# RWKV-7, GLA and stick-breaking block on one Trainium2 core: x transposed by tile, last RWKV unit reordered, output gain multiplied in early

## The chip, the core and the metric

The kernel runs on one core of a Trainium2 chip. The metric is the device time of one execution in microseconds. The kernel before has three timed executions: 1438.63, 1442.71 and 1443.05 us, so a median of 1442.71 us. One more execution was profiled.

## The reference, cut to what matters

One layer (DEPTH = 1) on 1024 frames of width 1024, in float32:

```
h    = rmsnorm(x, pre_mix_g)
proj = h @ w_in                                  # [1024 x 3216]
o_sb  = stick-breaking attention, 6 heads of 64
o_rw  = RWKV-7 time mix, 6 heads of 64: token shift, delta-rule state over time,
        group norm, bonus, and a gate  sigmoid(gd) @ g_up
o_gla = gated linear attention, 4 heads
x = x + rmsnorm(concat(o_sb, o_rw, o_gla) @ w_out, post_mix_g)
h = rmsnorm(x, pre_ffn_g)
x = x + rmsnorm(square(relu(h @ w_ff1)) @ w_ff2, post_ffn_g)
```

`rmsnorm(y, g)` is `y * rsqrt(mean(y*y) + 1e-6) * g`. In the change the first rmsnorm's transposes, the end of the RWKV part and the last rmsnorm are touched.

## The kernel before, in words

Five engines run their own instruction streams, written out by hand and joined by semaphores: TensorE (PE), VectorE (DVE), ScalarE (ACT), GpSimd (POOL) and SyncE (SP, which issues most DMAs). Nothing is planned at run time: each engine's order is the order in the code. The program has three stages, each a block that all engines leave together: `front` (projection and RWKV), `heads` (stick-breaking attention and GLA), `back` (output projection, MLP, last norm).

Full float32 products are made from float32r pairs: each operand is split into a high and a low part, and a product is three matmuls, low*high, high*high, high*low (line 1267 in `front`, 2618 and 2627 in `back`). ACT makes the high part by a rounding copy; DVE (for h) or POOL (for weights) makes the low part by subtracting.

**Start of `front`.** SP loads four tiles of x (128 frames each). For each tile ACT squares it and takes a root, and DVE scales it (line 800, semaphore `scaled`). PE first waits for all parameter rows (`loaded`), turns them into columns (line 1235; DVE copies the result to `col`), and waits for all four scaled tiles. Then for each of 8 column groups g it transposes the four tiles' pieces of that group into a PSUM bank (line 1248, 4 transposes each, `turned`). ACT (`take_high`, line 532, which needs `col`) and DVE (`take_low`, line 810, `hlow`) make the high and low part of h from that bank. There are four banks, so group g waits for `hlow` of group g-4. Only then does the first weight block (n = 0, 24 matmuls in the order low*high, high*high, high*low for each k) begin; its third matmul needs POOL's low part of the weights (line 484, four instructions a block). SP's loads of the next four x tiles wait for the eighth `turned`, and SP's load of weight block 3 stands behind them.

**The projection as filler.** The projection of all 1024 frames is two halves of 26 blocks of 24 matmuls. PE's code takes them from a generator, three matmuls (one step) at a time. After the first ten blocks the rest is spread through the RWKV units' work by the table `FILL` (line 163): `fill(i, label)` places as many steps in unit i at that label as the table says. `AT_LABEL` sums the steps up to a label; ACT and DVE use it in `serve` to take finished blocks at the fitting places. `t3` of the last unit holds 99, that is, all that is left.

**The RWKV units.** There are four units of 256 frames (`UN = 4`, `LAST = 3`). A unit ends in `scan`: four steps in which PE multiplies the state (`scan_step`), DVE scales the sum into the next state (line 1033), PE makes the output of the step before, and a step of filler follows (`s0` to `s2`). Then DVE adds the two parts of y (line 1161). For the last unit the following stands behind that: `centre` (lines 1001 to 1005), ACT's square, `variance` (1009, 1012), ACT's root, `normed` (1017), PE's `norm` (six transposes, line 1355), ACT's `affine` (line 659, three instructions), PE's `gate` (six matmuls, line 1361), DVE's `gated` (1021 to 1025), SP's store. PE has the filler of `t1` and `t2` ahead of `norm`, nothing between `norm` and `gate`, and `t3` behind `gate`.

**The early operands of `heads`.** ACT also splits the first attention pair's keys and queries of `heads` in the last unit (`split_early`, lines 670 and 671, `early_high`), just behind its copies of y. DVE makes their low parts in four instructions (lines 1216 and 1220), after the last unit's core: `early_key(0)` behind `centre`, `early_query(0)` behind `variance`, `early_key(1)` and `early_query(1)` behind `normed`.

**The end of `back`.** The second MLP product gives the rows in tiles of 128 frames. The last four tiles j have a left half `LO` (c21) and a right half `HI` (c22) of 512 columns. `finish_second(j)` on DVE: line 2523 takes the left half's mean square, line 2476 (in `tile_sum`) adds PE's last product into c22, ACT squares that sum (line 2234) into the left half of a scratch tile `junk`, line 2528 joins both halves' mean squares, ACT takes the root, line 2530 its reciprocal. Then for each half:

```
for dh, ds in enumerate((LO, HI)):
    dve.scalar_tensor_tensor(rows_out[t][:, ds], rows_out[t][:, ds], s0, postF[:, ds], ALU.mult, ALU.mult)   # L2534
    dve.tensor_tensor(rows_out[t][:, ds], rows_out[t][:, ds], slots[unit_slot(u)][:, ds], ALU.add)           # L2537
```

`postF` is the gain, `slots` the residual. SP stores each half when its sum is there (line 2043) and at the end waits for all stores.

Of the kernel before, what the change touches and what calls it, by code (L numbers as in the profile page):

```python
# [127 lines left out]
def front(nc, con, args, proj, mixed, levels_d, early_pair, left):  # L128
# [27 lines left out]
    for h in range(NH):  # L156
# [34 lines left out]
    with ExitStack() as st:  # L191
# [309 lines left out]
        def _(act):  # L501
# [285 lines left out]
            act.preload_act_table_set(EXP_LN)  # L787
            serve(LAST, "t3")

        @block.vector  # L790
        def _(dve):
# [262 lines left out]

            def core(i):
# [97 lines left out]
                scan_step(i, 1)  # L1153
                serve(i, "s1")
                scan_step(i, 2)
                serve(i, "s2")
                scan_step(i, 3)
                for h in range(2):
                    dve.wait_ge(s("y1"), i * 2 + h + 1)
                    dve.wait_ge(s("m_y2"), i + 1)  # L1160
                    dve.tensor_tensor(Y[:, :, CH[h]], Y[:, :, CH[h]], blocks6(Y2[h]), ALU.add).then_inc(s("y"), 1)
# [52 lines left out]
            def early_key(h):  # L1214
                dve.wait_ge(s("early_high"), 2 * h + 1)
                dve.tensor_tensor(e.kS[h][C:P, 0:USED], e.kd[h][C:P, 0:USED], e.kS[h][C:P, 0:USED].bitcast(F32), ALU.subtract)

            def early_query(h):
                dve.wait_ge(s("early_high"), 2 * h + 2)
                dve.tensor_tensor(e.qL[h][:], e.qd[h][:], e.qH[h][:].bitcast(F32), ALU.subtract)  # L1220

            centre(LAST)
            early_key(0)
            variance(LAST)
            early_query(0)
            normed(LAST)
            early_key(1)
# [4 lines left out]
        def _(pe):  # L1232
            pe.wait_ge(s("loaded"), 16 * len(PARAMS))
            pe.wait_ge(s("filled"), 1)
            pe.transpose(S[0][:, 0:P], rows, ident[:]).then_inc(s("col_mm"), 1)

            def projection_steps():

                for n in range(NBL):
                    half, at, wd, mu = BLOCKS[n]  # L1240
                    b = n % 2
                    if n == 0:
                        pe.wait_ge(s("scaled"), XH)
                        for g in range(KB):
                            if g >= 4:
                                pe.wait_ge(s("hlow"), g - 3)
                            for q in range(XH):
                                m = pe.transpose(turn_bank(g)[:, q * P:(q + 1) * P], xt[:, q, g * P:(g + 1) * P],
                                                 ident[:])
                            m.then_inc(s("turned"), 1)  # L1250
                            yield
# [9 lines left out]
                    for at_, (k, q) in enumerate(passes):  # L1261
                        if n % HALF_BLOCKS == 0 and q == 0:
                            pe.wait_ge(s("hlow"), half * KB + k + 1)
                        if q == 2 and k == 0:
                            pe.wait_ge(s(f"w_low{b}"), n // 2 + 1)
# [2380 lines left out]
```

## Time and profile before

| | |
|---|---|
| timed executions | 1438.63, 1442.71, 1443.05 us |
| profiled execution, its own time | 1436.79 us |
| its span, first to last instruction | 1435.1 us |
| PE busy | 1358.9 us, 95% |
| DVE busy | 871.1 us, 61% |
| ACT busy | 676.8 us, 47% |
| POOL busy | 324.5 us, 23% |
| moved by DMA | 201.07 MB, mean 140 GB/s |
| mean granted TensorE clock | 0.984 of full |

In a timeline the first number is the start in us from the start of the span, the second the duration in us, and the bracket holds the idle time of that engine before the row and what ended it.

### The profile page before, as it was taken

How to read it: one execution, taken by the hardware profiler on the slowest of the kernel's cores; microseconds unless marked ns; L12 is line 12 of the kernel's file. 1: busy time of each engine (PE TensorE's matmuls, PEld its weight loads, DVE VectorE, ACT ScalarE, POOL GpSimd, SP SyncE). 2: the span in 40 equal slices, each digit the busy share in tenths (PEclk: the TensorE clock that was granted, in tenths of full speed). 3: DMA queues.
4: the chain of work that ended last, by engine and by line, in shares of the span. 5: the costliest groups of instructions: out<-in, count | busy, mean ns of one | idle time of the engine just before them, and what ended most of it. 6: DMA issues, size and time to landing. Idle time of an engine off the chain costs nothing. (4 is left out here: it accounts for less than half of the span.)

```text
span 1435.1 us, 27696 instructions
## 1 busy us (share of the span) xinstructions
PE 1358.9 (95%) x11020; PEld 1063.8 (74%) x11020; DVE 871.1 (61%) x1347; ACT 676.8 (47%) x1249; POOL 324.5 (23%) x434
## 2 busy tenths in 40 slices
PE   6999989999999899898999889999999999999997
PEld 5877767777777566555677678888887788888886
DVE  6244261575752465667365787776665656669865
ACT  5533241352423387878354645445443434345541
POOL 6675544542432042435101300000000000000000
PEclk9999999999999799999999999999999999999999
DMA  6555333533225330404242254445444865787952
GB/s 204 145 156 150 103 82 89 149 85 84 62 75 125 122 75 3 90 2 137 89 156 103 81 165 159 142 147 158 157 136 147 279 194 179 257 269 252 305 188 103
DMA packets 191546, 201.07 MB, mean 140 GB/s; under 512 B 36669, under 2 KB 127994, under 8 KB 191418
## 3 DMA queue, kind: packets, MB, share of 16 engines
q1 hardware_dynamic: 145132, 169.47, 37.5%
q10 hardware_dynamic: 46286, 29.84, 7.5%
q8 instruction: 88, 1.44, 0.4%
q14 instruction: 40, 0.33, 0.1%
HBM read 145.06 MB, written 54.20 MB: 139 GB/s over the span
## 5 line engine op out<-in xcount | busy, mean ns | idle before, releaser
L484 POOL TENSOR_TENSOR fr_wL<-fr_raw,fr_wH 128x256 fp32r<-128x256 f32 (+1 forms) x208 | 164.2, 821 | 76.6 <-PE fr_ps_F L1267 54.2
L1267 PE MATMUL fr_ps_F<-fr_hL,fr_wH 128*128 128x512 f32 (+1 forms) x416 | 167.9, 404 | 2.8 <-DVE fr_hL L804 2.4
L1267 PE MATMUL fr_ps_F<-fr_hH,fr_wH 128*128 128x512 f32 (+1 forms) x416 | 166.6, 400 | 0.0
L1267 PE MATMUL fr_ps_F<-fr_hH,fr_wL 128*128 128x512 f32 (+1 forms) x416 | 113.4, 402 | 0.0
L1267 PEld LDWEIGHTS fr_ps_F<-fr_hL,fr_wH 128*128 128x128 f32 (+1 forms) x416 | 76.6, 184 | 22.9 <-issue 3.1
L2618 PE MATMUL all_ps_b<-ro_hH,ro_slot 128*128 128x512 f32 x272 | 88.4, 391 | 3.0 <-ACT pl_p L2120 1.5
L1267 PEld LDWEIGHTS fr_ps_F<-fr_hH,fr_wL 128*128 128x128 f32 (+1 forms) x416 | 76.2, 187 | 20.0 <-issue 3.2
L1267 PEld LDWEIGHTS fr_ps_F<-fr_hH,fr_wH 128*128 128x128 f32 (+1 forms) x416 | 76.8, 185 | 18.8 <-issue 2.3
L478 POOL CAST fr_wH<-fr_raw 128x1024 fp32r<-128x1024 f32 (+1 forms) x42 | 48.5, 1155 | 160.3 <-PE fr_ps_F L1267 140.0
L2627 PE MATMUL all_ps_b<-ro_hH 128*128 128x512 f32 x312 | 75.9, 389 | 0.0
L2627 PE MATMUL all_ps_b<-ro_y 128*128 128x512 f32 x300 | 72.7, 389 | 0.5 <-DVE ro_y L2454 0.5
L2627 PE MATMUL all_ps_b<-ro_w1A 128*128 128x512 f32 x300 | 72.8, 390 | 0.0
L2627 PE MATMUL all_ps_b<-ro_xt 128*128 128x512 f32 x300 | 72.5, 389 | 0.0
L3310 POOL COPY sb_E<-sb_row 1x512 f32<-1x512 f32 (+8 forms) x72 | 41.8, 581 | 116.3 <-ACT sb_row L3360 62.5
L3442 DVE SCALAR_TENSOR_TENSOR sb_E<-sb_E,all_ps_b 128x512 f32<-128x512 f32 (+8 forms) x84 | 41.2, 495 | 44.2 <-ACT sb_E L3345 43.7
L2627 PEld LDWEIGHTS all_ps_b<-ro_hH 128*128 128x128 f32 x312 | 58.6, 188 | 12.2
L2138 ACT ACTIVATE pl_hL<-pl_hL 128x512 f32<-128x512 f32 x48 | 30.4, 633 | 76.5 <-DVE pl_hL L2408 58.8
L2627 PEld LDWEIGHTS all_ps_b<-ro_y 128*128 128x128 f32 x300 | 56.2, 188 | 12.5 <-DVE ro_y L2454 0.9
L2627 PEld LDWEIGHTS all_ps_b<-ro_w1A 128*128 128x128 f32 x300 | 56.6, 189 | 11.9
L2627 PEld LDWEIGHTS all_ps_b<-ro_xt 128*128 128x128 f32 x300 | 56.3, 188 | 11.7
L2618 PEld LDWEIGHTS all_ps_b<-ro_hH,ro_slot 128*128 128x128 f32 x272 | 51.1, 188 | 14.6 <-issue 3.0
L553 ACT ACTIVATE fr_stage<-fr_ps_F 128x512 f32<-128x512 f32 (+1 forms) x32 | 19.1, 597 | 88.5 <-PE fr_ps_F L1267 75.9
(480 smaller groups left out, 3154.9 us busy)
## 6 DMA issues: line engine op xcount, KB each, us to landing
pl_slot<-in_w_ff SPq DMA_DIRECT2D x88, 256.0 KB, 4.4
pl_slot<-second_operands SPq DMA_DIRECT2D x75, 256.0 KB, 3.7
fr_raw<-in_w_in ACTq DMA_DIRECT2D x37, 512.0 KB, 4.2
second_operands<-pl_hL SPq DMA_DIRECT2D x64, 256.0 KB, 2.0
pl_hT<-in_w_ff SPq DMA_DIRECT2D x44, 256.0 KB, 4.5
projected<-fr_stage ACTq DMA_DIRECT2D x39, 256.0 KB, 4.4
pl_hT<-second_operands SPq DMA_DIRECT2D x37, 256.0 KB, 3.8
pl_xt<-in_w_ff SPq DMA_DIRECT2D x16, 512.0 KB, 5.6
```

Of the source, the lines that this page charges most:

```text
L478: pool.tensor_copy(wH[b][:, :, 0:wd], raw[b][:, :, 0:wd]).then_inc(s(f"w_high{b}"), 1)
L484: m = pool.tensor_tensor(wL[b][:, k:k + 2, 0:wd], raw[b][:, k:k + 2, 0:wd], wH[b][:, k:k + 2, 0:wd].bitcast(F32), ALU.subtract)
L553: act.activation(stage[b][0:wd, :], F[b][0:wd, :], ACT.Copy, scale=C ** -0.5 if at < SB_K else 1.0).then_inc(s(f"taken{b}"), 1)
L1267: m = pe.matmul(F[b][0:wd, :], w[b][:, k, 0:wd], a[:, k, :], start=(at_ == 0), stop=(at_ == len(passes) - 1))
L2138: act.activation(quads[quad], quads[quad], ACT.Relu).then_inc(rect_half, 1)
L2618: m = pe.matmul(bank[:], w[:, k, :], a[:, k, :], start=(begins and k == 0 and n == 0), stop=(k == QB - 1 and n == 2), skip_group_check=True)
L2627: m = pe.matmul(bank[:], a[:, 0, ts], w[:, 1, :], start=(begins and n == 0), stop=(ends and n == 2), skip_group_check=True)
L3310: pool.tensor_copy(SP[u % 4][0:1, known:HALF], row[(u - 2) % 4][0:1, known:HALF]).then_inc(s("placed"), 1)
L3442: dve.scalar_tensor_tensor(part(SP[u % 4], u), part(E[u % 4], u), CAP, part(Z[u % NZ], u), ALU.min, ALU.max).then_inc(s("sp"), 1)
```

## The change

It does four things.

1. **Transposes of x by tile.** PE no longer waits for all four scaled tiles. For each tile it waits for that tile alone and transposes its pieces of groups 0 to 3. The parameter rows are turned behind the first tile's. Groups 4 to 7 are transposed inside block n = 0, ahead of the first matmul of k = 0, 1, 2 and 3, each behind the wait for `hlow` of group k.
2. **A filler label `n2`.** In the last unit two steps (six matmuls) of filler stand between `norm` and `gate`; `t3` keeps the rest.
3. **Early differences.** DVE makes `early_key(0)`, `early_query(0)` and `early_key(1)` behind the last unit's scan steps 1, 2 and 3; only `early_query(1)` stays behind `normed`.
4. **Gain ahead of the root.** In `finish_second` c21 is multiplied by the gain in place ahead of the last sum, c22 by the gain into the right half of `junk` while ACT squares; then one instruction for each half multiplies by the root and adds the residual.

```diff
-            "t1": (19, 2, 2, 3), "tb": (1, 1, 1, 0), "t2": (12, 2, 2, 7), "t3": (8, 2, 2, 99)}
+            "t1": (19, 2, 2, 3), "tb": (1, 1, 1, 0), "t2": (12, 2, 2, 7), "n2": (0, 0, 0, 2), "t3": (8, 2, 2, 99)}
...
             act.preload_act_table_set(EXP_LN)
+            serve(LAST, "n2")
             serve(LAST, "t3")
...
                 scan_step(i, 1)
+                if i == LAST:
+                    early_key(0)
                 serve(i, "s1")
                 scan_step(i, 2)
+                if i == LAST:
+                    early_query(0)
                 serve(i, "s2")
                 scan_step(i, 3)
+                if i == LAST:
+                    early_key(1)
...
             centre(LAST)
-            early_key(0)
             variance(LAST)
-            early_query(0)
             normed(LAST)
-            early_key(1)
             early_query(1)
             gated(LAST)
...
-            pe.wait_ge(s("loaded"), 16 * len(PARAMS))
             pe.wait_ge(s("filled"), 1)
-            pe.transpose(S[0][:, 0:P], rows, ident[:]).then_inc(s("col_mm"), 1)
+
+            def turn_x(q, g):
+                return pe.transpose(turn_bank(g)[:, q * P:(q + 1) * P], xt[:, q, g * P:(g + 1) * P], ident[:])
...
                     if n == 0:
-                        pe.wait_ge(s("scaled"), XH)
-                        for g in range(KB):
-                            if g >= 4:
-                                pe.wait_ge(s("hlow"), g - 3)
-                            for q in range(XH):
-                                m = pe.transpose(turn_bank(g)[:, q * P:(q + 1) * P], xt[:, q, g * P:(g + 1) * P],
-                                                 ident[:])
-                            m.then_inc(s("turned"), 1)
-                            yield
+                        for q in range(XH):
+                            pe.wait_ge(s("scaled"), q + 1)
+                            if q == 1:
+                                pe.wait_ge(s("loaded"), 16 * len(PARAMS))
+                                pe.transpose(S[0][:, 0:P], rows, ident[:]).then_inc(s("col_mm"), 1)
+                            for g in range(4):
+                                m = turn_x(q, g)
+                                if q == XH - 1:
+                                    m.then_inc(s("turned"), 1)
...
+                        if n == 0 and q == 0 and k < 4:
+                            for r_ in range(XH):
+                                m = turn_x(r_, k + 4)
+                            m.then_inc(s("turned"), 1)
+                            yield
+                            yield
...
             norm(LAST)
+            fill(LAST, "n2")
             gate(LAST)
...
                 dve.tensor_scalar(s1, s1, 1.0 / D, EPS, ALU.mult, ALU.add).then_inc(fmean, 1)
+                dve.tensor_tensor(c21[j], c21[j], postF[:, LO], ALU.mult).then_inc(c21_gained, 1)
                 dve.wait_ge(m1_added, j + 1)
                 tile_sum(j, 25 + j, c22[j], c22[j], bankB[j][:], ALU.add, c22_made)
+                dve.wait_ge(fsq, 8)
+                dve.wait_ge(c22_made, j + 1)
+                if j:
+                    dve.wait_ge(final, 4 + 2 * j)
+                dve.tensor_tensor(junk[:, HI], c22[j], postF[:, HI], ALU.mult).then_inc(c22_gained, 1)
                 dve.wait_ge(fsq, 8 + j + 1)
...
-                for dh, ds in enumerate((LO, HI)):
-                    dve.scalar_tensor_tensor(rows_out[t][:, ds], rows_out[t][:, ds], s0, postF[:, ds], ALU.mult, ALU.mult
-                                             ).then_inc(finv, 1)
-                    dve.wait_ge(finv, 8 + 3 * j + 2 + dh)
-                    dve.tensor_tensor(rows_out[t][:, ds], rows_out[t][:, ds], slots[unit_slot(u)][:, ds], ALU.add
-                                      ).then_inc(final, 1)
+                dve.wait_ge(c21_gained, j + 1)
+                dve.scalar_tensor_tensor(rows_out[t][:, LO], rows_out[t][:, LO], s0, slots[unit_slot(u)][:, LO],
+                                         ALU.mult, ALU.add).then_inc(final, 1)
+                dve.wait_ge(c22_gained, j + 1)
+                dve.scalar_tensor_tensor(rows_out[t][:, HI], junk[:, HI], s0, slots[unit_slot(u)][:, HI],
+                                         ALU.mult, ALU.add).then_inc(final, 1)
```

## Rows read from the trace of the kernel before

**Rows 1.** The page, part 1: busy us, share of the span and instructions of each engine.

```profile
PE 1358.9 (95%) x11020; PEld 1063.8 (74%) x11020; DVE 871.1 (61%) x1347; ACT 676.8 (47%) x1249; POOL 324.5 (23%) x434
```

**Rows 2.** Timeline, PE, 9 to 30 us: transposes, first matmuls of blocks 0 and 1.

```profile
11.73 6.60 PE L1248 MATMUL fr_ps_K<-all_ident,fr_xt 128*128 128x128 f32 x32 [1.29 <-DVE fr_xt L800]
18.08 0.47 PE L1267 MATMUL fr_ps_F<-fr_hL,fr_wH 128*128 128x512 f32 x1
...
23.65 0.39 PE L1267 MATMUL fr_ps_F<-fr_hL,fr_wH 128*128 128x512 f32 x1
```

**Rows 3.** Timeline, all engines, 0 to 60 us: first high part, POOL's first low parts.

```profile
12.88 0.69 ACT L532 ACTIVATE fr_hH<-fr_ps_K,all_col 128x512 fp32r<-128x512 f32 x1 [0.84 <-PE fr_ps_K L1248]
12.94 5.56 POOL L484 TENSOR_TENSOR fr_wL<-fr_raw,fr_wH 128x256 fp32r<-128x256 f32 x8
```

**Rows 4.** Timeline, PE, 420 to 520 us: norm, gate, last filler, first work of heads.

```profile
478.39 0.87 PE L1355 MATMUL fr_ps_S<-all_ident,fr_Y 128*128 128x128 f32 x6 [0.73 <-DVE fr_Y L1017]
480.83 1.91 PE L1361 MATMUL fr_ps_S<-fr_low,fr_ups 64*128 64x256 f32 x6 [1.57 <-ACT fr_out L659]
...
483.08 3.04 PE L1267 MATMUL fr_ps_F<-fr_hH,fr_wL 128*16 128x512 f32 x8
488.11 0.63 PE L3508 MATMUL all_ps_b<-all_ident,early_vp 128*128 128x128 f32 x4 [2.00 <-PEq L82]
```

**Rows 5.** Windows: length, PE, PEld, DVE, ACT, POOL busy, granted clock, DMA share, GB/s.

```profile
482.00:484.00 2.00, 2.00 (x6) 0.50 (x6) 1.02 (x2) 0.08 (x1) 0.00 (x0) 0.50 0.00 0
484.00:486.00 2.00, 2.00 (x7) 0.60 (x5) 0.00 (x0) 0.00 (x0) 0.00 (x0) 0.67 0.56 197
...
492.00:495.00 3.00, 3.00 (x17) 2.76 (x17) 0.72 (x2) 1.82 (x8) 0.46 (x2) 0.50 0.94 321
```

**Rows 6.** Timeline, DVE, 420 to 520 us: scan steps, sum of y, differences, normed.

```profile
466.82 0.36 DVE L1033 TENSOR_TENSOR fr_state<-fr_ps_S,fr_wc 128x192 f32<-128x192 f32 x1 [1.70 <-PE fr_ps_S L1548]
468.89 0.36 DVE L1033 TENSOR_TENSOR fr_state<-fr_ps_S,fr_wc 128x192 f32<-128x192 f32 x1 [1.71 <-PE fr_ps_S L1548]
470.69 1.02 DVE L1161 TENSOR_TENSOR fr_Y<-fr_Y,fr_ps_K 128x384 f32<-128x384 f32 x2 [1.44 <-PE fr_ps_K L1558]
...
473.93 1.23 DVE L1216 TENSOR_TENSOR early_kS<-early_kd,early_kS 64x1034 fp32r<-64x1034 f32 x1
...
476.25 1.22 DVE L1220 TENSOR_TENSOR early_qL<-early_qd,early_qH 128x1024 fp32r<-128x1024 f32 x1
477.38 0.95 DVE L1017 TENSOR_TENSOR fr_Y<-fr_Y,fr_small 128x768 f32<-128x768 f32 x1
```

**Rows 7.** Timeline, ACT, 420 to 520 us: first early split, square, root, affine.

```profile
463.02 1.06 ACT L670 CAST early_kS<-early_kd 128x1034 fp32r<-128x1034 f32 x1
...
473.93 0.85 ACT L645 ACTIVATE fr_s<-fr_Y 128x768 f32<-128x768 f32 x1 [6.51 <-DVE fr_Y L1005]
...
476.62 0.21 ACT L651 ACTIVATE fr_small<-fr_small 128x12 f32<-128x12 f32 x1
...
479.30 1.48 ACT L659 ACTIVATE fr_out<-fr_ps_S,all_col 128x256 f32<-128x256 f32 x3 [1.98 <-PE fr_ps_S L1355]
```

**Rows 8.** Timeline, DVE, 1395 to 1436 us: the last tile's norm.

```profile
1428.02 0.16 DVE L2528 SCALAR_TENSOR_TENSOR bk_sn<-bk_sn 128x1 f32<-128x1 f32 x1 [0.79 <-ACT pl_hT L2234]
...
1428.65 0.75 DVE L2534 SCALAR_TENSOR_TENSOR pl_hL<-pl_hL,bk_sn,pl_p 128x512 f32<-128x512 f32 x1
...
1430.82 0.69 DVE L2537 TENSOR_TENSOR pl_hL<-pl_hL,pl_slot 128x512 f32<-128x512 f32 x1
```

**Rows 9.** Timeline, PE, 435 to 444 us: norm and gate of the unit before.

```profile
435.53 0.82 PE L1355 MATMUL fr_ps_S<-all_ident,fr_Y 128*128 128x128 f32 x6
436.10 0.94 PE L1267 MATMUL fr_ps_F<-fr_hH,fr_wL 128*128 128x512 f32 x3
...
442.18 1.56 PE L1361 MATMUL fr_ps_S<-fr_low,fr_ups 64*128 64x256 f32 x6 [0.65 <-ACT fr_out L659]
443.67 0.93 PE L1413 MATMUL fr_ps_K<-all_ident,fr_R 64*64 64x64 f32 x48
```

More of the change, by code:

```diff
@@ L1053, in diagonal_sums, with early_key, early_query @@
                                       AX.X, ALU.add).then_inc(s("diag"), 1)
+            def early_key(h):
+                dve.wait_ge(s("early_high"), 2 * h + 1)
+                dve.tensor_tensor(e.kS[h][C:P, 0:USED], e.kd[h][C:P, 0:USED], e.kS[h][C:P, 0:USED].bitcast(F32), ALU.subtract)
+            def early_query(h):
+                dve.wait_ge(s("early_high"), 2 * h + 2)
+                dve.tensor_tensor(e.qL[h][:], e.qd[h][:], e.qH[h][:].bitcast(F32), ALU.subtract)
             def core(i):
@@ L1213, in _ @@
                 core(i)
[L1214 to L1220, printed above, removed]
             centre(LAST)
-            early_key(0)
             variance(LAST)
-            early_query(0)
             normed(LAST)
-            early_key(1)
             early_query(1)
@@ L1899, in back @@
             "m3_taken", "c12_made", "m1_taken", "m1_added", "m7_added")]
-        m4_taken, c11_made, c21_made, c22_made = [r.sem(n) for n in ("m4_taken", "c11_made", "c21_made", "c22_made")]
+        m4_taken, c11_made, c21_made, c22_made, c21_gained, c22_gained = [r.sem(n) for n in (
+            "m4_taken", "c11_made", "c21_made", "c22_made", "c21_gained", "c22_gained")]
         gain_in, fsq, fmean, froot, finv, final = [r.sem(n) for n in ("gain_in", "fsq", "fmean", "froot", "finv", "final")]
@@ L2530, in finish_second @@
                 dve.reciprocal(s0, s0).then_inc(finv, 1)
-                dve.wait_ge(finv, 8 + 3 * j + 1)
+                dve.wait_ge(finv, 8 + j + 1)
                 dve.wait_ge(u_in[unit_slot(u)], IN_COUNT[u])
-                for dh, ds in enumerate((LO, HI)):
-                    dve.scalar_tensor_tensor(rows_out[t][:, ds], rows_out[t][:, ds], s0, postF[:, ds], ALU.mult, ALU.mult
-                                             ).then_inc(finv, 1)
-                    dve.wait_ge(finv, 8 + 3 * j + 2 + dh)
-                    dve.tensor_tensor(rows_out[t][:, ds], rows_out[t][:, ds], slots[unit_slot(u)][:, ds], ALU.add
-                                      ).then_inc(final, 1)
+                dve.wait_ge(c21_gained, j + 1)
[4 more added lines that the diff above has]
+                                         ALU.mult, ALU.add).then_inc(final, 1)
             for j in range(4):
```

## The prediction

> **What bounds the kernel now.** I read the page first: PE is busy 95% of the span [rows 1], so only stretches where PE waits, or runs at the lower clock, have anything to give. The change touches three, and I read the timeline of each, engine by engine.
>
> At the start [rows 2] PE waits 1.29 us for the last scaled tile, then issues 32 transposes from 11.73 to 18.08, one each 6.35/32 = 0.20 us; block 0's 24 matmuls take 18.08 to 23.65, 0.232 us each. From there the reader sees PE going straight on into block 1. ACT's first high part starts at 12.88; POOL makes the low parts of two weight blocks from 12.94, so block 0's half is there at 12.94 + 5.56/2 = 15.72 [rows 3].
>
> At the end of the RWKV part [rows 4] PE idles 0.73 us before `norm`, 1.57 us before `gate`, and then has nine matmuls of filler left: the gate starts at 480.83, the eight last matmuls run from 483.08 to 486.12, and `heads` begins at 488.11, 2.0 us after. The windows [rows 5] add what no idle row says: after those two pauses the granted clock is 0.50 (1.2 GHz) in 482 to 484 and still in two thirds of 484 to 486, so gate and filler run at half speed. DVE shows who made the first pause [rows 6]: `normed` at 477.38 stands behind a key difference (1.23 us at 473.93) and a query difference (1.22 us at 476.25), though ACT's square was done at 473.93 + 0.85 = 474.78 and its root at 476.62 + 0.21 = 476.83 [rows 7]. In the scan, DVE idles 1.70, 1.71 and 1.44 us [rows 6].
>
> At the very end DVE alone works: from the reciprocal on, four instructions from 1428.65 to 1430.82 + 0.69 = 1431.51, while 0.79 us earlier on it waited idle for ACT's square [rows 8].
>
> **The change part by part.**
>
> *Differences in the scan.* Key 0 goes into the 1.70 us gap, query 0 into 1.71, key 1 into 1.44: 1.23, 1.22 and 1.23 us [rows 6], with 0.47, 0.49 and 0.21 us to spare. Behind each on DVE stands the next scan step or the sum of y, for which PE waits, so any excess is paid in full; I cost it at nothing. The new wait is for ACT's splits: the first is ready at 463.02 + 1.06 = 464.08 [rows 7], the first difference would start at 466.82 - 1.70 = 465.12 [rows 6], 1.0 us later; the next splits follow at about 1 us against gaps of 2. Taken away behind the scan: 2.45 us ahead of `normed`. `variance` now begins when the key difference ends, 473.93 + 1.23 = 475.16, and could begin behind the square at 474.78, so ACT's root would be some 0.35 us earlier, so `normed` could end near 477.5 instead of 478.33. PE's filler ends at 478.39 - 0.73 = 477.66 [rows 4]. What is late next is therefore PE itself, and the gain is the idle 0.73 us.
>
> *Filler `n2`.* Six matmuls go into the 1.57 us that PE waits for ACT's `affine` (1.48 us from 479.30 [rows 7], unchanged but 0.73 earlier). At 0.232 us they take 1.39: they fit. The gate starts at 480.83 - 0.73 = 480.10. At the full clock the six gate matmuls take 443.67 - 442.18 = 1.49 us [rows 9] instead of about 1.84, so 0.35 less; behind them three matmuls, 0.70 us, instead of nine at 3.04/8 = 0.38, 3.42 us: 2.72 less. Sum 0.73 + 0.35 + 2.72 = **3.8 us**. That the clock stays full is my choice: PE's pauses of 2.3 us shrink to some 0.2. If it falls all the same, the six filler matmuls take 2.28 and overrun the gap by 0.71, and the gain is 0.73 - 0.71 + 6 x 0.38 = 2.3. If the compared runs before had no low stretch, it is 0.73 + 1.39 = 2.1. Ends: 2.1 and 3.9.
>
> *Gain ahead of the root.* The left half's multiplication falls into DVE's wait for PE's last product; the right half's (0.69, like the addition [rows 8]) into the 0.79 us wait for ACT's square, with 0.1 to spare. Then two instructions of 0.75 stand where four did: the last ends at about 1428.65 + 0.67 + 0.75 = 1430.07 instead of 1431.51. **1.4 us** off the path, on which SP's last store follows. The stores of the two halves now leave 0.7 instead of 1.4 us apart; were they to hinder each other fully, 0.7 would be left. Ends 0.7 and 1.4. For the other tiles nothing counts: PE ends later than DVE does with them.
>
> *Transposes by tile.* PE now turns the first three tiles while the others are scaled, so after the fourth there are 4 transposes instead of 16 ahead of group 3. But block 0's third matmul needs POOL's low part at 15.72 [rows 3], which the change does not move (nor does the wait for the parameter rows count, now behind the first tile's transposes: it ended before the last scaling did). Behind it stand 22 matmuls and 12 transposes. A transpose costs 0.20 us here, (436.10 - 435.53)/6 = 0.095 at the `norm` of the unit before [rows 9]: the clock row says 1.00 in both places, but the factor of two is that of the two levels, and I take the first as 1.2 GHz. At full speed the rest is 22 x 0.232 + 12 x 0.095 = 6.2 us, at half speed about 11.9. If the rate rises at time T, block 0 ends at T + 6.2 x (1 - (T - 15.76)/11.9). T = 18, as before, gives 23.0, 0.6 us better than 23.65. T = 22.2, as long after steady work begins as now (11.73 to 18.1), gives 25.1, 1.4 worse. At 482 the low level lasted until about 485.3 under steady matmuls, some 3.4 us [rows 5]; the same from 15.76 gives T = 19.2 and 23.6: **0.0**. I take that, since it is the nearest row with such matmuls, and keep both ends. Behind it DVE's masks, SP's loads of x and of weight block 3 slip by 1 to 3 us; they are needed two blocks later or more, 2 x 24 x 0.232 = 11 us; without that cover each us late would be a us of PE.
>
> A rule of the Trainium skill speaks against this part: TensorE: Matmul & The Clock Gate, Part 4: PE-mode transpose, says that the full clock does not engage for transposes. By it, block 0 with its transposes mixed in would stay slow as a whole. This trace does not agree: before 18.08 PE did nothing but transposes, and block 0 then ran at 0.232 us a matmul from its start [rows 2]. The sum by the page would be that of the third rival's first step.
>
> **Sum.** 3.8 + 1.4 + 0.0 = 5.2 us. The profiled execution took 1436.79 us, 1.7 more than its span, and would take 1431.6. It stands 5.9 us below the median of the three runs, so against the median: 1442.7 - 5.2 = **1437.5 us**.
>
> **The rivals.**
>
> 1. *PE's clock comes up late at the start.* For it: the short bursts from 8.3 us on and the wait until 15.72 put pauses where now 32 transposes run without one. Against: steady matmuls brought it back in 3.4 us [rows 5]. Cost 0.9 to 1.4: gain 3.8 to 4.3, time 1438.4 to 1438.9. Chance 0.22.
> 2. *The clock pays less at the RWKV end.* A fall in spite of the filler, or runs before that had none: 2.1 to 2.3 instead of 3.8, gain 3.6, time 1439.1. For it: the fall is one event of one execution. Against: both pauses stand in the code, whatever the execution. Chance 0.19.
> 3. *The slow level holds on: slower than before.* Place: PE's block 0 and what follows. All of block 0 at half speed ends at 15.76 + 11.9 = 27.7, 4.0 us late, gain 1.2, time 1441.5; each further us at 1.2 GHz costs 0.5. From T = 30.1 on the gain of 5.2 is eaten; T = 36 would give about 1445.6. For it: in 492 to 495 PE is busy throughout and the clock stays 0.50 [rows 5]. Against: that is small work; with matmuls of 512 columns the clock came back [rows 5]. Its first step is what the rule of TensorE: Matmul & The Clock Gate, named above from the Trainium skill, would give. Chance 0.05, half of it over 0.3% slower.
> 4. *The saving at the RWKV end does not arrive.* `heads` starts earlier, but loads that wait for stores hold it: only the 1.4 us at the end are left, 1441.3. For it: `heads` reads what the last blocks stored. Against: its first matmuls use the early operands, and all it waits for moves with the stage before. Chance 0.05.
>
> **How the numbers follow.** My forecast has 0.49. About 0.3%, 4.3 us, is what a measurement of this kernel can tell from no change. The forecast's own range, 4.4 to 6.0 us, is over it nearly always, rivals 1 and 2 lie just under it and pass it now and then by the spread of the runs: faster 0.54. Same 0.43, slower 0.03, from rival 3. The range: the low end is the largest gain (0.6 + 3.9 + 1.4 = 5.9) from a median like the lowest run, 1438.63, rounded up to 1433.5, since both together are rare; the high end is 1441.3, which takes in rivals 1, 2 and 4.
>
> **What would show it.** Right: early differences inside DVE's gaps between scan steps, with PE's scan as long as now; no pause over 0.3 us before `norm`; six matmuls between `norm` and `gate`; a granted clock of 1.00 to the end of the filler, and `heads` beginning near 484.3, give or take what the start does; two instructions of 0.75 behind the last reciprocal. Wrong: block 1 beginning past 24.6; a scan step waiting for a difference; a granted clock of 0.50 in the gate; `heads` taking longer from its first to its last matmul than now; the last store landing less than 1 us earlier behind PE's last matmul.

## The result, and the profile after

| | before | after |
|---|---|---|
| eight executions of each on one chip, median | 1441.42 us | 1432.34 us |
| lowest and highest of the eight | 1437.36, 1443.81 us | 1428.25, 1437.08 us |
| ratio of the times, 95% interval | | 0.9942 [0.9922, 0.9961] |
| profiled execution, own time | 1436.79 us | 1432.52 us |
| its span | 1435.1 us | 1430.8 us |
| its mean granted TensorE clock | 0.984 | 0.987 |

The change makes the kernel faster, by more than the forecast 5.2 us in this comparison (0.58% of 1441 is 8.4 us), and 1432.34 lies 1.2 us below the low end of the range. Measured twice more on other chips, the same kernel gave 0.9954 [0.994, 0.9969] and 0.9957 [0.9945, 0.997], that is 6.6 and 6.2 us. The 5.2 forecast from 1442.7 is a ratio of 0.9964; it lies in the last two intervals and outside the first.

**The page, part 1, after** (busy us, share, instructions), beside [rows 1]:

```profile
PE 1356.4 (95%) x11020; PEld 1063.1 (74%) x11020; DVE 871.6 (61%) x1347; ACT 675.3 (47%) x1249; POOL 324.6 (23%) x434
```

PE does the same 11020 matmuls, and nothing was taken from its work. The 2.5 us less say little by themselves: a second profile of the unchanged kernel has PE busy for 1356.2 us.

**The RWKV end after: PE's timeline** (start, duration, engine, line, what it does, how many, idle before), beside [rows 4]:

```profile
480.55 0.87 PE L1366 MATMUL fr_ps_S<-all_ident,fr_Y 128*128 128x128 f32 x6
481.18 0.48 PE L1278 MATMUL fr_ps_F<-fr_hH,fr_wH 128*16 128x512 f32 x1
481.50 1.33 PE L1278 MATMUL fr_ps_F<-fr_hH,fr_wL 128*16 128x512 f32 x5
482.99 1.56 PE L1372 MATMUL fr_ps_S<-fr_low,fr_ups 64*128 64x256 f32 x6 [0.17 <-ACT fr_out L659]
484.48 0.87 PE L1278 MATMUL fr_ps_F<-fr_hH,fr_wL 128*16 128x512 f32 x3
487.34 0.63 PE L3527 MATMUL all_ps_b<-all_ident,early_vp 128*128 128x128 f32 x4 [1.99 <-PEq L82]
```

The pause of 0.73 us ahead of `norm` is gone, the 1.57 us ahead of the gate have become 0.17, and the gate takes 1.56 us instead of 1.91. From the start of `norm` to the start of `heads` it is 487.34 - 480.55 = 6.79 us, before it was 488.11 - 478.39 = 9.72. The 2 us at the end of the stage, in which PE's sequencer passes from block to block, stand as they did.

**Windows over the same place, after** (length, busy us of PE, PEld, DVE, ACT, POOL, granted clock, DMA share, GB/s), beside [rows 5]:

```profile
482.00:484.00 2.00, 1.83 (x9) 1.05 (x8) 0.96 (x1) 1.98 (x4) 0.00 (x0) 1.00 0.00 0
484.00:486.00 2.00, 1.35 (x6) 0.35 (x4) 1.02 (x2) 0.83 (x2) 0.00 (x0) 1.00 0.00 0
...
490.00:492.00 2.00, 2.00 (x12) 1.85 (x11) 0.89 (x3) 1.15 (x6) 0.35 (x2) 0.50 0.85 301
```

The granted clock stays at 1.00 (2.4 GHz) through gate and filler, where it was 0.50 and 0.67. The low stretch at the start of `heads` (0.50 in 490 to 492) remains.

**DVE after, the scan and the norm**, beside [rows 6]:

```profile
468.20 1.23 DVE L1058 TENSOR_TENSOR early_kS<-early_kd,early_kS 64x1034 fp32r<-64x1034 f32 x1
469.87 0.36 DVE L1034 TENSOR_TENSOR fr_state<-fr_ps_S,fr_wc 128x192 f32<-128x192 f32 x1 [0.44 <-PE fr_ps_S L1559]
470.15 1.22 DVE L1062 TENSOR_TENSOR early_qL<-early_qd,early_qH 128x1024 fp32r<-128x1024 f32 x1
471.94 0.36 DVE L1034 TENSOR_TENSOR fr_state<-fr_ps_S,fr_wc 128x192 f32<-128x192 f32 x1 [0.57 <-PE fr_ps_S L1559]
472.33 1.23 DVE L1058 TENSOR_TENSOR early_kS<-early_kd,early_kS 64x1034 fp32r<-64x1034 f32 x1
473.74 1.02 DVE L1176 TENSOR_TENSOR fr_Y<-fr_Y,fr_ps_K 128x384 f32<-128x384 f32 x2 [0.17 <-PE fr_ps_K L1569]
...
479.54 0.96 DVE L1018 TENSOR_TENSOR fr_Y<-fr_Y,fr_small 128x768 f32<-128x768 f32 x1 [0.52 <-ACT fr_small L651]
```

Each difference fits between two scan steps, with 0.44, 0.57 and 0.17 us to spare (the forecast said 0.47, 0.49 and 0.21); each scan step still waits for PE, never for a difference. `normed` now waits for ACT's root, no longer behind two differences.

**The last tile after: DVE**, beside [rows 8]:

```profile
1424.51 0.69 DVE L2544 TENSOR_TENSOR pl_hT<-pl_hL,pl_p 128x512 f32<-128x512 f32 x1
1425.21 0.16 DVE L2547 SCALAR_TENSOR_TENSOR bk_sn<-bk_sn 128x1 f32<-128x1 f32 x1
...
1425.83 0.75 DVE L2553 SCALAR_TENSOR_TENSOR pl_hL<-pl_hL,bk_sn,pl_slot 128x512 f32<-128x512 f32 x1
1426.50 0.74 DVE L2556 SCALAR_TENSOR_TENSOR pl_hL<-pl_hT,bk_sn,pl_slot 128x512 f32<-128x512 f32 x1
```

The right half's gain (0.69 us) fills the wait for ACT's square, so the joining of the mean squares at 1425.21 does not wait. From the first instruction behind the reciprocal on DVE needs 1427.24 - 1425.83 = 1.41 us instead of 1431.51 - 1428.65 = 2.86. The span ends 3.6 us after DVE's last instruction in both profiles, so the two stores, now 0.7 us apart, do not hinder each other.

**The start after: PE** beside [rows 2], with the spacing of the matmuls as the thing to read:

```profile
8.42 1.08 PE L1240 MATMUL fr_ps_K<-all_ident,fr_xt 128*128 128x128 f32 x4 [8.42 <-DVE fr_xt L801]
...
14.12 1.09 PE L1240 MATMUL fr_ps_K<-all_ident,fr_xt 128*128 128x128 f32 x4 [1.01 <-DVE fr_hL L811]
14.86 0.78 PE L1278 MATMUL fr_ps_F<-fr_hL,fr_wH 128*128 128x512 f32 x1
15.44 0.63 PE L1278 MATMUL fr_ps_F<-fr_hH,fr_wH 128*128 128x512 f32 x1
15.94 0.80 PE L1278 MATMUL fr_ps_F<-fr_hH,fr_wL 128*128 128x512 f32 x1
...
18.21 0.39 PE L1278 MATMUL fr_ps_F<-fr_hH,fr_wL 128*128 128x512 f32 x1
...
23.47 0.39 PE L1278 MATMUL fr_ps_F<-fr_hL,fr_wH 128*128 128x512 f32 x1
```

Until about 18 the matmuls stand 0.5 to 0.6 us apart, from 18.21 on 0.23: T, the time at which PE comes to its full rate, is about 18, not the 19.2 that I chose, and block 1 begins at 23.47, 0.18 us before its old place. The trace's list of granted clock levels agrees: its first entry is 1.00 at 18.16 us, and at 17.69 in the kernel before. Ahead of the first entry the window views show 1.00 as well, so the 1.00 that the prediction found in the clock row at the first transposes stands for no entry.

### The profile page after: what moved, and what is told of

The parts are those of the page before. It is cut to its first block and busy times, and to the rows that moved or that the text cites. A ratio compares the mean times of both kernels' runs of the same rounds, so it can differ in the third digit from the quotient of the medians.

```text
span 1430.8 us, 27701 instructions
## 1 busy us (share of the span) xinstructions
PE 1356.4 (95%) x11020; PEld 1063.1 (74%) x11020; DVE 871.6 (61%) x1347; ACT 675.3 (47%) x1249; POOL 324.6 (23%) x434
## 5 line engine op out<-in xcount | busy, mean ns | idle before, releaser
L2637 PE MATMUL all_ps_b<-ro_wo,ro_slot 128*128 128x512 f32 x252 | 59.2, 390 | 1.7 <-DVE pl_hT L2412 1.7
```

Of the source, the lines that this page charges most:

```text
L2637: m = pe.matmul(bank[:], w[:, k, :], a[:, k, :], start=(begins and k == 0 and n == 0), stop=(k == QB - 1 and n == 2), skip_group_check=True)
```

## The experiments

They came on three chips, each with executions of the kernel before on the same chip: 35 with a median of 1438.0 us, 29 with 1437.52, 20 with 1437.79. The profiles tell more than the times here, since a part is worth about as much as an interval is wide. So the table at the end of this section sets the same five distances side by side for all of them. The times are medians; a ratio stands beside its 95% interval.

**Tail alone.** Part 4 of the diff and nothing else:

```diff
+                dve.tensor_tensor(c21[j], c21[j], postF[:, LO], ALU.mult).then_inc(c21_gained, 1)
...
+                dve.tensor_tensor(junk[:, HI], c22[j], postF[:, HI], ALU.mult).then_inc(c22_gained, 1)
...
-                for dh, ds in enumerate((LO, HI)):
```

> Only the gain ahead of the root (part 4). Sum theory: each part gives what the prediction said and the rest of the measured 9.1 us is spread between executions; this one gives 1.4 us (ratio 0.9990), with the last instruction of VectorE some 1.4 us nearer to TensorE's last matmul. Clock theory: the rest comes from stretches of 1.2 GHz that the parts at the start or at the RWKV end take away; this part touches no matmul, so it gives the same 1.4 us.

Measured: 1437.64 us, 0.9993 [0.9979, 1.0007]. The interval holds the forecast 1.4 us (0.9990) and also nothing. The distance on which it works is sharp: from the start of PE's last group of matmuls to DVE's end it is 5.91 or 5.92 us in all six profiles without part 4 and 4.46 to 4.48 in all eight with it. The 1.4 us are there.

**RWKV end alone.** Parts 2 and 3:

```diff
+"n2": (0, 0, 0, 2)
...
             norm(LAST)
+            fill(LAST, "n2")
             gate(LAST)
...
                 scan_step(i, 1)
+                if i == LAST:
+                    early_key(0)
```

> Only the two parts at the RWKV end (filler n2 and early differences). Sum theory: 3.8 us (ratio 0.9974). Clock theory, end: 6 us or more (0.9958 or less), because most executions of the kernel before hold more 1.2 GHz there than the profiled one did. Clock theory, start: 3.8 us as well.

Measured: 1434.47 us, 0.9979 [0.9961, 0.9996], 3.0 us, between 0.6 and 5.6. `norm` to `heads` takes 6.80 us. This is the largest part.

**Start alone.** Part 1:

```diff
+                        for q in range(XH):
+                            pe.wait_ge(s("scaled"), q + 1)
...
+                        if n == 0 and q == 0 and k < 4:
+                            for r_ in range(XH):
+                                m = turn_x(r_, k + 4)
```

> Only the transposes by tile (part 1). Sum theory: 0 us, between -0.6 and +1.4 (ratio 0.9996 to 1.0010). Clock theory, start: 2.5 us faster or more (0.9983 or less), because block 0 then ends earlier in most executions than in the profiled one. Clock theory, end: 0 us.

Measured: 1438.02 us, 1.0002 [0.9986, 1.0018]; block 1 begins at 23.48. Alone, the start is worth nothing that can be seen, as forecast.

**The kernel before, unchanged**, as a yardstick; no edit.

> The kernel before, unchanged, as a second profiled execution of it and as a measure of the spread. All theories: ratio 1.000 within 0.002. Its profile says whether the first profiled execution, 4.6 us under the median, held fewer low-clock stretches than others: clock theory expects a profiled time nearer 1441 to come with more time at 0.50, about 2 us of it for each us.

Measured: 1437.75 us, 0.9998 [0.9986, 1.001]. Its profile shows the two pauses again, and the clock falls again, deeper than in the profile that I read:

```profile
477.32 0.87 PE L1355 MATMUL fr_ps_S<-all_ident,fr_Y 128*128 128x128 f32 x6 [0.73 <-DVE fr_Y L1017]
479.76 2.92 PE L1361 MATMUL fr_ps_S<-fr_low,fr_ups 64*128 64x256 f32 x6 [1.57 <-ACT fr_out L659]
...
488.61 0.63 PE L3508 MATMUL all_ps_b<-all_ident,early_vp 128*128 128x128 f32 x4 [2.00 <-PEq L82]
```

The pauses are the same to 0.01 us; the gate takes 2.92 us instead of 1.91, and `norm` to `heads` 11.29 instead of 9.72. So the low stretch belongs to the code, and how much of it falls on the gate differs from execution to execution. All five profiles that keep the 1.57 us pause have it, so one form of rival 2, that the runs compared had none, has nothing for it.

**The whole change again.** No edit to it.

> The whole change again, on the same chip and against the same runs as its parts. Sum theory: the parts measured alone (0.9993, 0.9979, 1.0002) multiply to 0.9974, and this gives 0.996 to 0.998; the first 9.1 us (0.9942) was partly the spread of few runs. Interaction theory: the parts help each other (fewer low-clock stretches together than each alone), and this gives 0.994 again.

Measured: 1431.19 us, 0.9954 [0.994, 0.9969]. Its start differs from that of the first profile of the same program:

```profile
13.91 0.63 PE L1240 MATMUL fr_ps_K<-all_ident,fr_xt 128*128 128x128 f32 x4 [1.02 <-DVE fr_hL L811]
14.30 0.48 PE L1278 MATMUL fr_ps_F<-fr_hL,fr_wH 128*128 128x512 f32 x1
14.62 0.40 PE L1278 MATMUL fr_ps_F<-fr_hH,fr_wH 128*128 128x512 f32 x1
15.71 0.50 PE L1278 MATMUL fr_ps_F<-fr_hH,fr_wL 128*128 128x512 f32 x1 [0.70 <-POOL fr_wL L484]
...
22.17 0.39 PE L1278 MATMUL fr_ps_F<-fr_hL,fr_wH 128*128 128x512 f32 x1
```

Here the full rate is there from the first matmul on (the first entry of the clock's list, 1.00, is at 13.53 us), and the third one waits for POOL's low part until 15.71 (the forecast bound was 15.72). Block 1 begins 1.5 us earlier than before.

The three parts measured alone multiply to 0.9974, 3.7 us, against 0.9954, 6.6 us, for the whole. Each interval is some 2 us wide to either side, so whether the parts help each other is not shown.

**Filler `n2` alone** (part 2) and **early differences alone** (part 3) take the second experiment apart:

```diff
# first
+            fill(LAST, "n2")
# second
+                    early_key(0)
```

> Only the filler n2. Own theory: TensorE fills its wait before the gate; 1.4 us of filler leave the end (three matmuls instead of nine behind the gate), the pause before norm stays, so the clock may still fall: 1.4 to 3 us (0.9980 to 0.9990). Rival: the clock's fall is the whole matter and one filled pause is enough: 3.0 us or more.

> Only the early differences. Own theory: norm starts when the filler ends, 0.7 us earlier, and the longer pause before the gate stays, so the clock falls as before: 0.7 us (0.9995). Rival: a difference holds up a scan step; then the scan is longer than before and nothing or a loss is left.

Measured: `n2` alone 1436.96 us, 0.9987 [0.9974, 0.9999]; the differences alone 1436.78 us, 0.9989 [0.9974, 1.0003]. PE's timeline with `n2` alone:

```profile
478.66 0.87 PE L1356 MATMUL fr_ps_S<-all_ident,fr_Y 128*128 128x128 f32 x6 [0.73 <-DVE fr_Y L1018]
...
481.10 1.56 PE L1362 MATMUL fr_ps_S<-fr_low,fr_ups 64*128 64x256 f32 x6 [0.17 <-ACT fr_out L659]
```

and with the differences alone:

```profile
476.83 0.87 PE L1358 MATMUL fr_ps_S<-all_ident,fr_Y 128*128 128x128 f32 x6
479.27 1.56 PE L1364 MATMUL fr_ps_S<-fr_low,fr_ups 64*128 64x256 f32 x6 [1.57 <-ACT fr_out L659]
...
481.07 3.51 PE L1270 MATMUL fr_ps_F<-fr_hH,fr_wL 128*16 128x512 f32 x8
```

Each part removes the pause that it was to remove and leaves the other. With the 0.73 us pause left but the 1.57 filled, the gate and the filler behind it keep the full clock (granted 1.00 until 485.2). With the 1.57 left, eight filler matmuls still take 3.51 us, that is 0.44 each: half speed (granted 0.50 from 480.9 to 484.3). The other profiles say the same: in all five with the 1.57 us pause the granted clock falls to 0.50 between 0.2 us ahead of its end and 2.1 us behind it, and in none of the nine without it does it fall ahead of the filler's end. So it is the pause ahead of the gate that cost the clock; the pause ahead of `norm` cost its own 0.73 us and no more that can be seen (`norm` to `heads` takes 9.75 us without it, 9.48 to 11.29 with it). For `n2` alone the expectation said that the clock may still fall; in the profile it does not, and its rival has the mechanism right: one filled pause is enough. The times are too wide to tell: 1.9 us for `n2`, between 0.1 and 3.7, and 1.6 for the differences, between a loss of 0.4 and 3.7.

**SP's early loads ahead of the scan.** The first profile of the change has a pause that no wait explains, 2.25 us among 64x64 matmuls, and 1.3 us later a low stretch:

```profile
458.04 0.33 PE L1539 MATMUL fr_ps_K<-fr_gu,fr_rb 64*64 64x64 f32 x3
460.61 0.21 PE L1539 MATMUL fr_ps_K<-fr_gu,fr_rb 64*64 64x64 f32 x1 [2.25 <-issue]
...
463.47 0.43 PE L1542 MATMUL fr_ps_K<-fr_nat_v,fr_rk 64*64 64x64 f32 x4
```

"issue" means that PE waited for nothing that the profile shows. The windows there (columns as above, the granted clock is the third from the end):

```profile
458.00:460.00 2.00, 0.36 (x4) 0.19 (x4) 0.00 (x0) 0.00 (x0) 0.00 (x0) 1.00 0.94 228
460.00:462.00 2.00, 1.39 (x47) 1.39 (x48) 0.00 (x0) 0.00 (x0) 0.00 (x0) 0.97 0.14 36
462.00:464.00 2.00, 2.00 (x42) 2.00 (x41) 0.00 (x0) 0.48 (x1) 0.00 (x0) 0.50 0.00 0
```

The DMA engines are 94% busy from 458 to 460, in the end of the burst of loads that SP issues for `heads`; they were as busy from 450 on, when PE ran. If the pause comes from the burst, it should move with it:

```diff
+                if i == LAST:
+                    load_early(sp)
                 finish(i - 1)
...
-            load_early(sp)
```

> The whole change, and SyncE issues the early loads of keys, queries and values ahead of the store of the unit before, so some 15 us earlier. The changed kernel's trace has a TensorE pause of 2.25 us at 458.4, put down to no releaser, among small matmuls, and 0.50 clock from 461.9 to 465.3. Theory: the loads fill the DMA engines from 446 to 461 and hold up TensorE's next instructions; with them gone by then the pause and the low stretch go, 2 to 4 us less than the whole change alone. Rival: the pause belongs to the instruction stream itself and stays at 1.4 to 2.4 us; then nothing is gained.

Measured: 1435.19 us, 0.9978 [0.9963, 0.9993]. The pause did move, with the loads, some 14 to 17 us earlier:

```profile
444.01 0.51 PE L1425 MATMUL fr_ps_K<-all_ident,fr_R 64*64 64x64 f32 x20 [1.61 <-issue]
```

None is left near 458. But a low stretch follows it here too, 0.50 from 444.5 to 447.9, in the windows:

```profile
440.00:445.00 5.00, 3.15 (x82) 2.57 (x85) 2.11 (x3) 0.57 (x3) 0.49 (x1) 0.95 1.06 261
445.00:450.00 5.00, 5.00 (x98) 3.66 (x93) 1.02 (x2) 1.33 (x4) 0.00 (x0) 0.71 0.03 9
```

Block 1 to `heads` takes 460.41 us, the second shortest of all, but a stretch at 0.50 near 360 us, which twelve of the fourteen profiles have, is missing in this one. That the pause goes with the loads is shown. That moving it gains time is not: the kernel is no faster than the whole change, and the mean granted clock of its twelve executions, 0.9835, is that of the kernel before beside them, against 0.9864 of the whole change. What of the burst holds PE, the fetching of instructions for one, no run tests; the last section has what the traces show of it.

**The loads in two bursts** (keys and queries there, values at the old place):

```diff
+        def load_early_values(q):
             e.load_blocks(q, e.vp, slice(0, P), proj[SB_V:SB_V + P, :], s("early_v"))
...
+                if i == LAST:
+                    load_early(sp)
...
-            load_early(sp)
+            load_early_values(sp)
```

> The whole change, with the twelve early loads of keys and queries issued ahead of the store of the unit before, near 426 us, and the loads of the values left behind it, near 445. With all of them moved, TensorE's pause without a releaser moved too, from 457.8 or 460.6 to 444.0 us, the end of the burst of loads. Theory: the pause comes where a burst of loads meets TensorE's small matmuls, so a shorter burst that ends before 439 and a second one of 4 us leave no pause over 1 us; 1 to 3 us less than the whole change alone (0.993 to 0.995). Rival: the clock and time depend on more than that pause; a pause shows up behind the second burst, and the time is that of the whole change or worse.

Measured: 1436.34 us, 0.9989 [0.9971, 1.0007], a miss: two pauses, of 1.03 and 1.94 us, one behind each burst, and a smaller gain than the whole change.

```profile
443.61 0.51 PE L1428 MATMUL fr_ps_K<-all_ident,fr_R 64*64 64x64 f32 x20 [1.03 <-issue]
...
450.15 2.83 PE L1500 MATMUL fr_ps_K<-fr_aw,fr_R 64*64 64x128 f32 x47 [1.94 <-issue]
```

In the second pause the DMA engines are idle (share 0.02 or less in every half us from 448 to 450), so it is not busy DMA engines as such that hold PE. The mean granted clock of its twelve executions is 0.9828, against 0.9838 of the kernel before beside them and 0.9860 of the whole change. So the gain went with the clock; the profiled execution, at 1432.69 us one of the fastest of the twelve, does not show where, and this stays open.

**The whole change without the start** (parts 2 to 4):

```diff
-                            pe.wait_ge(s("scaled"), q + 1)
...
+                        pe.wait_ge(s("scaled"), XH)
...
-                        if n == 0 and q == 0 and k < 4:
```

> The whole change without the transposes by tile (parts 2, 3 and 4). Sum theory: the start is worth 0 to 0.6 us (block 1 begins at 23.25 to 24.14 us in six profiles without it, at 22.17 to 23.48 in four with it), so this gives nearly all of the whole change, 0.9955 to 0.9970, 4.3 to 6.5 us. Rival: the start helps more in company than alone, and without it 2 us or more of the gain go (0.9968 or more, and clearly behind the whole change).

Measured: 1435.55 us, 0.9975 [0.9959, 0.999], against 0.9957 [0.9945, 0.997] of the whole change on the same chip: the means are 2.4 us apart, as the rival has it, but the intervals still overlap, so it is not clearly behind the whole change. Parts 2 to 4, for which the forecast said 5.2 us, have 3.6 us, between 1.4 and 5.9.

**POOL's low parts ahead of the last masks**, since POOL now holds the third matmul:

```diff
-            for n in range(6):
-                same_block(same[n], 2 << n)
...
+            for n in range(4):
+                same_block(same[n], 2 << n)
             split(0)
+            for n in range(4, 6):
+                same_block(same[n], 2 << n)
             split(1)
```

> The whole change, and GpSimd makes the low part of weight block 0 ahead of its last four masks, from about 12.1 instead of 12.9 us. Theory: where the clock is full early, block 0's third matmul waits 0.70 us for that low part (15.71 in the second profile of the whole change), so this wait goes and block 1 begins up to 0.7 us earlier, near 21.5; where the clock is at 1.2 GHz until 18, TensorE itself is the bound and block 1 still begins near 23.3. Rival: the low part is not what holds block 0; the third matmul waits as before. The time differs from the whole change's by less than the interval.

Measured: 1433.6 us, 0.9967 [0.9955, 0.998]. The low part comes earlier and block 1 begins at 21.45, as expected, 0.7 to 0.8 us sooner than in the two repeated profiles of the whole change. The time is no better than theirs, within the intervals; this profile has a pause of 2.38 us ahead of 459.92 and the low stretch behind it.

**The whole change once more**, beside these:

> The whole change once more, for the spread and beside the three above. Sum theory: 0.9955 within 0.0015; a third profile shows whether the clock falls between the filler's end and the gate (expected: not), and where it stands at the start.

Measured: 1431.78 us, 0.9957 [0.9945, 0.997].

The distances, all from timelines (us): the start of block 1 on PE; from there to the start of `heads`; in it, from the start of `norm` to that of `heads`, and the "issue" pause in the scan's preparation; from `heads` to the end of the span.

| kernel | block 1 at | block 1 to `heads` | `norm` to `heads` | pause | `heads` to end |
|---|---|---|---|---|---|
| before, two profiles | 23.65, 24.14 | 464.46, 464.47 | 9.72, 11.29 | 1.43, 1.52 | 947.0, 947.5 |
| tail alone | 23.25 | 466.38 | 9.71 | 1.00 | 946.2 |
| start alone | 23.48 | 467.27 | 9.48 | 2.37 | 948.5 |
| `n2` alone | 23.60 | 461.86 | 6.80 | 1.21 | 945.9 |
| differences alone | 23.52 | 463.06 | 9.75 | 1.00 | 947.8 |
| RWKV end alone | 23.74 | 461.91 | 6.80 | 2.36 | 947.6 |
| change without start | 23.76 | 460.86 | 6.80 | 1.21 | 949.2 |
| whole change, first profile | 23.47 | 463.87 | 6.79 | 2.25 | 943.5 |
| whole change, again | 22.17, 22.24 | 460.90, 460.23 | 6.80, 6.80 | 1.26, 0.73 | 946.4, 947.1 |
| loads ahead | 23.16 | 460.41 | 6.80 | moved | 947.0 |
| loads in two bursts | 23.52 | 460.91 | 6.80 | moved | 946.5 |
| POOL first | 21.45 | 465.24 | 6.80 | 2.38 | 946.4 |

## Why the prediction was wrong in its number and mostly right in its steps

**The step that failed is the base**, and with it the low end of the range: "It stands 5.9 us below the median of the three runs, so against the median: 1442.7 - 5.2", and "rounded up to 1433.5, since both together are rare". (Without the rounding the end would be 1438.63 - 5.9 = 1432.7, still above 1432.34.) The three executions were too few to stand for the kernel. Of 84 later ones only 9 took 1442 us or more, and their median is 1437.96, a good us from the profiled 1436.79. Against the profiled execution the text had 1431.6; the three medians of the whole change are 1432.34, 1431.19 and 1431.78. So the trace was nearer to the level, and the choice of the median moved the forecast 5.9 us up. That 1431.6 hits so well is luck in part: the profiled execution was 1.2 us faster than the later median, and the gain of 5.2 us was 1.0 to 1.4 too small. Of the 5.2 us by which 1437.5 is too high, 4.7 are the base, by the later median. In the first comparison the kernel before again stood high, at 1441.42 us with eight executions, of which those three are a part; the five others have a median of 1440.13, so whether chance or that chip made it so stays open. As the whole change has the same level in all three, this is also why that comparison's gain is the largest.

**RWKV end, 3.8 us: right, within the spread of the distances.** Block 1 to `heads` was 464.46 and 464.47 us in the unchanged kernel. In the three profiles that have parts 2 and 3 in company, the loads at their old place and a pause of 0.73 to 1.26 us it is 460.86, 460.90 and 460.23: 3.8 us less on the mean. The close agreement has chance in it: of the two unchanged profiles the second has 3.4 us more at 0.50 near 480 and 3.4 less near 360, and tail alone, whose RWKV end is unchanged, takes 466.38 with one more such stretch near 238; against all three the difference is 4.4. The pauses in the scan's preparation differ too (1.43 and 1.52 against 0.73 to 1.26). The terms hold as well. The pause of 0.73 us is gone with the differences alone; the gate and filler terms, forecast 0.35 + 2.72 = 3.07, show as 9.72 - 6.80 = 2.92. What I had too small is the upper end: in the second profile of the kernel before the same stretch takes 11.29 us, so the filler is worth up to 4.5 in such an execution. `heads` was to begin "near 484.3, give or take what the start does": without the start it begins at 484.62, with it at 483.07 and 482.47. In the first profile of the change it begins at 487.34, and the scan's preparation shows why: a pause of 2.25 us instead of some 1.2, and half speed from 461.9 to 465.3, which do not belong to the whole change as such, since start alone and RWKV end alone have the like and two other profiles of the same program have not.

**Tail, 1.4 us: right**, 5.91 to 4.46 in the distance named above.

**Start, 0.0 us: a term that was mis-sized, the second step that failed.** Block 1 begins at 23.67 us on the mean of the seven profiles without part 1; with it at 23.16 to 23.52 in four, at 22.17 and 22.24 in the two repeats. The choice that failed is "T = 19.2": the first entry of the clock's list, 1.00, is at 17.80 to 18.32 us in four profiles, and at 13.44 to 13.72 in the repeats and with POOL first, ahead of the first matmul. "I take the first as 1.2 GHz", for the transposes at 0.20 us, fits that list. My better end, 0.6 us, went with T = 18, where the profiles show 0.2 to 0.5; I had not allowed for a clock that rises earlier than before, and that is where the 1.5 us come from. Rivals 1 and 3, which had the clock come up later, are out in every profile: none has block 1 past 23.52. In time the start is worth nothing that can be seen alone (1.0002) and 2.4 us on the means in company; 1.5 of these stand in the profiles, the rest is within the spread. With 1.5 for this term the sum would be 6.7 us, near the 6.2 and 6.6 measured; how many of the timed executions started so is not known.

The rule that I weighed there is the one in the Trainium skill's page TensorE: Matmul & The Clock Gate, Part 4: PE-mode transpose, by which transposes do not bring the full clock. These traces do not agree with it: in the repeat PE had done nothing but transposes, with pauses between them, when the clock's list shows 1.00 at 13.53, and its last four before the first matmul already stand (14.30 - 13.91)/4 = 0.10 us apart. The kernel before has its 1.00 at 17.69, ahead of its first matmul at 18.08.

**Rival 2 (the clock pays less at the RWKV end): out**, in both its forms. The filler keeps the clock in all nine profiles that have it (`norm` to `heads` 6.79 or 6.80 us), and all five with the pause lost it, the kernel before in both of its profiles.

**Rival 4 (the saving does not arrive): out.** `heads` to the end takes 947.0 and 947.5 us in the kernel before and 943.5 to 947.1 in the whole change. With the tail's 1.4 us added back that is 944.9 to 948.5, on both sides of the old values: `heads` gives nothing back beyond the spread.

**Where the rest of the gain is.** The timed executions list the mean granted clock. The whole change has 0.9864 and 0.9860 on the two later chips, the kernel before 0.9835 and 0.9838 beside it. The span is 1435 us, so each 0.001 is at most 1.4 us, and 0.0025 at most 3.6 of the 6.2 to 6.6. Up to a good half of the gain can thus be PE at full speed for longer, of which the profiles place some in the gate and its filler and some in the repeats' start; the pauses taken out and the tail are the rest.

## What to carry to other kernels

A pause costs twice when the clock falls behind it, so fill the one that the clock answers to (here 1.57 us ahead of the gate) with work that must be done anyway. Where a median of three and the profiled execution differ by more than the change is worth (here 5.9 against 5.2 us), the range has to hold both bases. When a part is worth no more than an interval, measure a distance between two rows on either side of it: for the tail it was sharp to 0.02 us where the times were not.

## What was not expected of the hardware

- **PE pauses with a burst of loads, without a wait that the profile shows.** In all twelve profiles with SP's early loads at their place PE stops for 0.73 to 2.38 us among 64x64 matmuls, and the pause moves when the loads move. In the four with 2.25 us or more the granted clock was 0.50 soon after (from 459.2, 460.9, 461.9 and 461.9 on); in the other eight, with 1.52 or less, it stayed at 1.00 there. Length alone does not decide it: behind the moved pause of 1.61 us the clock fell to 0.50 at 444.5, behind the one of 1.94 us it stayed at 1.00.
- **A lead on what holds PE.** The page of the profile lists a queue for instructions (packets, MB, share of the DMA engines' time):

```profile
q8 instruction: 88, 1.44, 0.4%
```

These are packets of 16 KB, most of them 4 to 7 us apart in the scan's preparation. In all fifteen pauses of this kind, in fourteen profiles, one of them had landed 1.25 to 1.61 us before PE went on, also in the pause from 448.2 to 450.15, where the DMA engines were idle but for that packet. That PE was waiting for its next instructions fits every case; no run here tests it.

- **The spread between executions goes with the clock.** Over the 84 later executions of the kernel before, time and mean granted clock go together with a correlation of -0.80, some 1.2 us for each 0.001.
- **The low stretch at the start of `heads` is shorter with part 1.** The granted clock is 0.50 there for 13.7 us in all seven profiles without the transposes by tile, and for 10.2 in all seven with them. No run shows why, and the spread of `heads` to the end (943.5 to 949.2 us) hides what it is worth.
- **The same program starts at either speed.** The whole change came to the full clock (first 1.00 in the trace's list) at 13.53 and 13.44 us in two profiles and at 18.16 in one; no run here shows what decides it. The Trainium skill, TensorE: Matmul & The Clock Gate, Part 1: The HAM clock gate, says that the point at which one kernel comes to the full clock varies from run to run; the traces agree.
